# Dense attention of both request groups as one unrolled sequence, with hi and lo of q stacked on the partitions

## The chip, the cores and the metric

The kernel runs on one core of one Trainium2 chip. Times are device microseconds (us) of a whole execution. TensorE is written PE, its weight loads PEld, VectorE DVE, ScalarE ACT, GpSimd POOL; SyncE (SP) issues nearly all DMAs here. The kernel before took 4413.96 us (median of 3 runs, 4412.61 to 4430.58).

## The reference

Two layers of a hybrid encoder are applied to a prompt of 1024 rows and a sample of 256 rows, with shared weights. What matters here is the dense differential attention of four heads. Each head has two components c of q and k, 64 wide, and one v, 128 wide:

```python
def one_block(qblk):                      # 128 queries, all keys
    s = jnp.einsum('bqhcd,bkhcd->bhcqk', qblk, k).astype(jnp.float32) * scale
    p = jax.nn.softmax(s, axis=-1)
    a = p[:, :, 0] - lam * p[:, :, 1]
    return jnp.einsum('bhqk,bkhe->bqhe', a.astype(v.dtype), v)
```

`scale` is 1/8, and `lam` is a number computed from four short vectors of the layer. Around it stand the projection with rotary embedding (ahead), a sliding-window attention, the output projection, a routed mixture of 16 experts and a gated embedding (behind).

## The kernel before, in words

The program is a loop over the two layers, and in it one stage after the other, each a block in which all engines start together and at whose end all have finished. `stage_project` writes q and k, turned, to `qkT` in DRAM and v to `v`. Then `stage_dense` (L406) is called twice, for the prompt (S = 1024) and for the sample (S = 256), then `stage_window`, and then the rest.

A step n of `stage_dense` is one head h and one tile t of 128 queries: 8 tiles per head for the prompt, 2 for the sample. A score of full precision is made of three passes of PE (`split_matmul`, L107 to L109): q_hi·k_hi, q_hi·k_lo, q_lo·k_hi, where hi is the value rounded to the format fp32r and lo what the rounding left. Component 0 lies on partitions 0 to 63 and component 1 on 64 to 127, so each pass uses 64 rows of the array, and a step has 2 components x 2 chunks of 512 keys x 3 passes = 12 passes (6 of 256 keys for the sample).

Per step: PE scores one component; DVE takes the row maximum (L562) and a small product with -scale (L564); ACT takes the exponential with the row's sum (L537). DVE then makes 1/sum (L587), a coefficient (L589) and e0 + coef·e1 (L591, "combine"). PE turns the 128 x 1024 result in eight blocks (L620), ACT copies them to SBUF (L529), PE multiplies them with v (L633, two f32 matmuls in the trace for each block), and DVE scales the result into `mix` (L579). The orders are fixed in the code: PE does in turn scores(n, 0), turn(n-2), scores(n, 1), value(n-2). The score tile `ps_s` holds one step for each component, so scores(n, c) wait for the exponential of step n-1.

At each new head, K is loaded to `k_raw`, then ACT rounds it (`k_hi`, L522) once all scores of the head before are done (`scored`, L521), DVE makes `k_lo` (L570), and only then PE may go on (`k_split`, L611). q is split for each tile (L514, L557). The steps of the prompt are a loop over heads with eight steps written out in it; those of the sample are written out.

## Time and profile before

| | |
|---|---|
| median of 3 runs | 4413.96 us (4412.61 to 4430.58) |
| profiled execution: its own time, first to last instruction (span) | 4417.6 us |
| PE busy | 4010.8 us, 91% |
| PEld busy | 3525.3 us, 80% |
| DVE busy | 1454.2 us, 33% |
| ACT busy | 1082.8 us, 25% |
| POOL busy | 181.2 us, 4% |
| mean granted clock of PE | 0.903 of full speed |
| prompt and sample stages, layer 0 | 339.9 to 633.4 us of the span |
| the same, layer 1 | 2547.1 to 2847.1 us |

The profiled execution is known by its span alone, which is 3.6 us above the median of the runs. A granted clock of 1.0 is 2.4 GHz and of 0.5 is 1.2 GHz; a value between them is a mean over a stretch that had both. A matmul's own duration holds its way through the array, and matmuls are pipelined, so the distance from one start to the next tells what it costs in a stream. "Idle before" is time in which the engine had nothing, and the arrow behind it names what ended it. In this view of groups, `d_st` is the tile of small columns (maxima, sums, coefficients).

### The profile page before, as it was taken

The page shows a single profiled execution, that of the slowest core. Times are in us where ns is not written, and L with a number is a line of the kernel's source. Part 1 is how long each engine was busy: PE and PEld are TensorE (multiplying, and loading weights), DVE is VectorE, ACT ScalarE, POOL GpSimd, SP SyncE. Part 2 cuts the span into 40 slices and gives each one's busy share as a digit, 9 for nine tenths or more (in the row PEclk, how much of TensorE's full clock was granted, in tenths as well). Part 3 has the DMA queues.
Part 4 walks back from the last instruction along what each step waited for, and adds up shares of the span by engine and source line. Part 5 has one row for each costly group of instructions (what it writes and reads, how often), then busy time and mean ns, then how long its engine had stood idle before and what let it go on. Part 6 is the DMA issues. An engine that isn't in the chain of part 4 may idle for free. (4 is left out here: it accounts for less than half of the span.)

```text
span 4417.6 us, 62566 instructions
## 1 busy us (share of the span) xinstructions
PE 4010.8 (91%) x23812; PEld 3525.3 (80%) x23812; DVE 1454.2 (33%) x2818; ACT 1082.8 (25%) x2072; POOL 181.2 (4%) x274
## 2 busy tenths in 40 slices
PE   5997969989799999997969979699887999999979
PEld 4886748776699999997758867478757999999977
DVE  4555653345300000001455556433452000000013
ACT  3224433423100000001432244344221000000014
POOL 0000000000001111110000000000000100011100
PEclk9997966689899999998989978666988999999989
DMA  5211020022687778775341110100217777777843
GB/s 174 65 57 45 19 55 16 27 87 84 210 244 243 242 244 247 243 242 166 110 135 65 59 44 18 40 31 27 101 69 246 240 238 243 242 242 242 248 147 111
DMA packets 552885, 619.35 MB, mean 140 GB/s; under 512 B 27760, under 2 KB 515312, under 8 KB 552688
## 3 DMA queue, kind: packets, MB, share of 16 engines
q1 hardware_dynamic: 540480, 575.87, 40.6%
q0 software_dynamic: 12288, 41.95, 4.2%
q8 instruction: 70, 1.15, 0.1%
q14 instruction: 47, 0.39, 0.0%
HBM read 541.73 MB, written 81.26 MB: 141 GB/s over the span
## 5 line engine op out<-in xcount | busy, mean ns | idle before, releaser
L1425 PE MATMUL e_ps_w<-e_xt,e_w 128*128 128x160 f32 x8192 | 1126.9, 300 | 1.2 <-ACT e_xt L1317 1.2
L1425 PEld LDWEIGHTS e_ps_w<-e_xt,e_w 128*128 128x128 f32 x8192 | 1118.4, 191 | 2.2 <-issue 1.4
L1425 PE MATMUL e_ps_w<-e_hid,e_w 128*128 128x160 f32 x4096 | 580.2, 300 | 0.0
L1425 PEld LDWEIGHTS e_ps_w<-e_hid,e_w 128*128 128x128 f32 x4096 | 560.8, 190 | 2.0
L1369 DVE TENSOR_TENSOR e_hid<-e_ps_w,e_gate 128x320 f32<-128x320 f32 x128 | 63.0, 492 | 930.0 <-PE e_ps_w L1425 930.0
L107 PE MATMUL p_ps_mm<-p_w_hi,p_ht_hi 128*128 128x512 f32 (+1 forms) x800 | 308.0, 385 | 32.6 <-DVE p_w_lo L307 20.2
L1356 DVE TENSOR_SCALAR e_yp<-e_ps_y,vals 128x256 f32<-128x256 f32 x128 | 61.9, 484 | 735.8 <-PE e_ps_y L1401 735.8
L109 PE MATMUL p_ps_mm<-p_w_hi,p_ht_lo 128*128 128x512 f32 (+1 forms) x800 | 299.7, 375 | 0.0
L108 PE MATMUL p_ps_mm<-p_w_lo,p_ht_hi 128*128 128x512 f32 (+1 forms) x800 | 299.2, 374 | 0.0
L1333 ACT ACTIVATE e_gate<-e_ps_w 128x320 f32<-128x320 f32 x128 | 55.9, 437 | 923.7 <-PE e_ps_w L1425 923.7
L107 PE MATMUL d_ps_s<-d_k_hi,d_q_hi 64*128 64x512 f32 (+1 forms) x288 | 142.3, 505 | 93.1 <-DVE d_q_lo L557 78.3
L1340 ACT ACTIVATE e_yt<-e_ps_w 128x320 f32<-128x320 f32 x128 | 55.9, 437 | 661.7 <-PE e_ps_w L1425 661.7
L562 DVE TENSOR_REDUCE d_st<-d_ps_s 128x1 f32<-128x1024 f32 (+1 forms) x160 | 169.9, 1062 | 141.5 <-PE d_ps_s L109 141.5
L107 PEld LDWEIGHTS p_ps_mm<-p_w_hi,p_ht_hi 128*128 128x128 f32 x800 | 153.9, 192 | 60.9 <-DVE p_w_lo L307 22.0
L537 ACT ACTIVATE d_e<-d_ps_s,d_st 128x1024 f32<-128x1024 f32 (+1 forms) x160 | 157.3, 983 | 162.6 <-DVE d_st L564 162.6
L872 PEld LDWEIGHTS w_ps_o<-w_v,w_at 128*128 128x128 f32 x960 | 179.3, 290 | 16.3 <-issue 8.7
L872 PE MATMUL w_ps_o<-w_v,w_at 128*128 (+1 forms) x960 | 186.3, 381 | 6.2 <-ACT w_at L771 6.2
L633 PEld LDWEIGHTS d_ps_o<-d_v,d_at 128*128 128x128 f32 x1088 | 147.8, 217 | 36.9 <-issue 26.8
L109 PEld LDWEIGHTS p_ps_mm<-p_w_hi,p_ht_lo 128*128 128x128 f32 x800 | 153.6, 192 | 27.4
L108 PEld LDWEIGHTS p_ps_mm<-p_w_lo,p_ht_hi 128*128 128x128 f32 x800 | 154.2, 193 | 24.4
L633 PE MATMUL d_ps_o<-d_v,d_at 128*128 (+1 forms) x1088 | 165.4, 310 | 7.5 <-ACT d_at L529 7.5
L107 PEld LDWEIGHTS d_ps_s<-d_k_hi,d_q_hi 64*128 64x128 f32 x288 | 61.5, 217 | 131.2 <-DVE d_k_lo L570 62.0
(191 smaller groups left out, 5453.0 us busy)
## 6 DMA issues: line engine op xcount, KB each, us to landing
e_w<-in_w_gate_e SPq DMA_DIRECT2D x128, 1024.0 KB, 5.2
e_w<-in_w_up_e SPq DMA_DIRECT2D x128, 1024.0 KB, 6.5
e_w<-in_w_down_e SPq DMA_DIRECT2D x128, 1024.0 KB, 5.3
p_w_raw<-in_w_in SPq DMA_DIRECT2D x18, 1024.0 KB, 5.4
qkT<-p_qk_st SPq DMA_DIRECT2D x60, 256.0 KB, 2.3
p_x<-y SPq DMA_DIRECT2D x20, 512.0 KB, 3.6
m_x<-y SPq DMA_DIRECT2D x20, 512.0 KB, 4.0
y<-m_x SPq DMA_DIRECT2D x20, 512.0 KB, 2.6
```

The source lines that it names most:

```text
L107: pe.matmul(out, a[0], b[0], start=first, stop=False)
L108: pe.matmul(out, a[0], b[1], start=False, stop=False)
L109: return pe.matmul(out, a[1], b[0], start=False, stop=last)
L537: act.activation(e[:, b, c, :], ps_s[:, c, 0:S], ACT.Exp, bias=neg_max(b)[:, c:c + 1], scale=SCALE, accum_out=sums(b)[:, c:c + 1]).then_in ...
L562: ch.link(dve.tensor_reduce(mx(b)[:, c:c + 1], ps_s[:, c, 0:S], AX_X, ALU.max))
L633: mm = pe.matmul(ps_o[:, tb % 2, 0:P], at[:, k, :], v[:, hb, k, :] if isinstance(hb, int) else v[:, bass.ds(hb, 1), k, :].squeeze(1), star ...
L872: mm = pe.matmul(ps_o[:, g, :], at[:, k, g, :], v[:, bass.ds(fb + k, 1), n * HD:(n + 1) * HD].squeeze(1), start=k == 0, stop=k == 2)
L1333: act.activation(gate[:], out, ACT.Silu).then_inc(silu_done, 1)
L1340: act.activation(yt[:, q % 2], out, ACT.Copy).then_inc(yt_done, 1)
L1356: dve.tensor_scalar(yp[:, c], ps_y[:, q % 2, 0:CH], io["vals"][:, 0, bass.ds(e, 1)], None, ALU.mult)
L1369: dve.tensor_tensor(hid[:, 2 * q:2 * q + 2, :], ps_w[:, (2 * q + 1) % 4, 0:B2 * SLOTS].rearrange("p (k t) -> p k t", k=B2), gate[:], ALU.m ...
L1425: mm = pe.matmul(ps_w[:, s % 4, m * SLOTS:(m + 1) * SLOTS], w[:, s % RING, k, m * P:(m + 1) * P], (xt if s < 8 else hid)[:, k, :], start=k ...
```

## The change

`stage_dense` and its two calls go; one `stage_attend` (L386 of the changed kernel) takes their place, and nothing else changes.

- The steps of both request groups are one list: 8 of the sample, then 32 of the prompt, all written out in the program. `groups` are the (request group, head) pairs; `chunks` are runs of up to four query tiles.
- `q_two` has q_hi of a component on partitions 0 to 63 and q_lo on 64 to 127 (both already times scale); `k_raw` holds each component's K on both halves, so `k_hi` and `k_lo` do too. A score is q_two·k_hi + q_two·k_lo: two passes of 128 rows, 8 passes per prompt step. Each q and K is read from DRAM twice.
- `k_hi` and `k_lo` have two buffers, and the next head's K is split while this head runs, component by component (ACT `k_turn` at steps 2 and 3 of a prompt head, DVE one step later; at steps 0 and 1 of a sample head). `k_raw` has one buffer: its next load waits for `k_lo_done`.
- q is split for four tiles at once (two for the sample), one chunk ahead (`q_turn`).
- The scaling into `mix` moves from DVE to ACT (L514 of the changed kernel); DVE's product with -scale goes (the maximum is negated by the instruction that takes it).
- The value products follow one step later and are cut in two halves. ACT's and PE's orders are those shown in the diff. `at` and the small columns get more buffers. v of the prompt is one load of 2 MB, v of the sample one of 0.5 MB.

```diff
+        at_c = {2 + lag: (0,), 3 + lag: (1,)} if S == PROMPT else {lag: (0, 1)}
...
+                load_q(0)
+                load_k(0)
...
+                load_q(1)
+                load_k(1)
+                sp.dma_start(v_s[:], io["v"][PROMPT:ROWS, 0:DA_HEADS * P].rearrange("(k p) d -> p k d", p=P)).then_inc(v_loaded[PROMPT], 16)
+                for n in range(N):
+                    off, S, h, t, g, j = steps[n]
+                    if chunks[j][4] == n and j + 2 < len(chunks):
+                        load_q(j + 2)
+                    if groups[g][3] == n and g and g + 1 < len(groups):
+                        load_k(g + 1)
+                    if n == 1:
+                        sp.dma_start(v_p[:], io["v"][0:PROMPT, 0:DA_HEADS * P].rearrange("(k p) d -> p k d", p=P)).then_inc(v_loaded[0], 16)
...
             @block.scalar
+                for n in range(N + 4):
+                    if 1 <= n <= N:
+                        exponent(n - 1, 1)
+                    if 2 <= n < N + 2:
+                        act.wait_ge(turned, n - 1)
+                        if n >= 4:
+                            act.wait_ge(valued, n - 3)
+                        act.activation(at[:, n % 2, 0:kb, :], ps_t[:, 0:kb, :], ACT.Copy).then_inc(at_done, 1)
+                    if n < N:
+                        exponent(n, 0)
+                    if n >= 4:
+                        store(n - 4)
+                    if n < N:
+                        for g, c in k_turn(n, 0):
+                            split_k(g, c)
+                        j = q_turn(n, 0)
+                        if j is not None:
+                            split_q(j)
...
             @block.vector
+                for n in range(N + 1):
+                    if n < N:
+                        maximum(n, 0)
+                    if n >= 1:
...
+                        dve.scalar_tensor_tensor(e[:, m % 2, 0, 0:S], e[:, m % 2, 1, 0:S], coef[:, b:b + 1], e[:, m % 2, 0, 0:S], ALU.mult, ALU.add).then_inc(combined, 1)
+                    if n < N:
+                        j = q_turn(n, 1)
+                        if j is not None:
+                            split_q(j)
+                        maximum(n, 1)
+                        for g, c in k_turn(n, 1):
+                            split_k(g, c)
...
             @block.tensor
-                        mm = split_matmul(pe, ps_s[:, c, c0:c0 + CW], (q_hi[rows, b, :], q_lo[rows, b, :]), (k_hi[rows, c0:c0 + CW], k_lo[rows, c0:c0 + CW]))
+                        pe.matmul(ps_s[:, c, c0:c0 + cw], q, k_hi[:, g % 2, c, c0:c0 + cw], start=True, stop=False)
+                        mm = pe.matmul(ps_s[:, c, c0:c0 + cw], q, k_lo[:, g % 2, c, c0:c0 + cw], start=False, stop=True)
...
+                for n in range(N + 3):
+                    if n < N:
+                        scores(n, 0)
+                    if 2 <= n < N + 2:
+                        turn(n - 2)
+                    if n >= 3:
+                        value(n - 3, 0)
+                    if n < N:
+                        scores(n, 1)
+                    if n >= 3:
+                        value(n - 3, 1)
...
-                        stage_dense(nc, sem, layer, io, 0, PROMPT)
-                        stage_dense(nc, sem, layer, io, PROMPT, SAMPLE)
+                        stage_attend(nc, sem, layer, io)
```

On PE, in the middle of a prompt head, a turn, the passes of one component and the value products stood like this before (`d_ps_s` are scores, `d_ps_t` the turned blocks, `d_ps_o` the products with v):

```order
L620 MATMUL d_ps_t<-ident,d_e 128x128 x8
L107 MATMUL d_ps_s<-d_k_hi,d_q_hi 128x512
L108 MATMUL d_ps_s<-d_k_lo,d_q_hi 128x512
L109 MATMUL d_ps_s<-d_k_hi,d_q_lo 128x512
L107 MATMUL d_ps_s<-d_k_hi,d_q_hi 128x512
L108 MATMUL d_ps_s<-d_k_lo,d_q_hi 128x512
L109 MATMUL d_ps_s<-d_k_hi,d_q_lo 128x512
L633 MATMUL d_ps_o<-d_v,d_at 128x128 x8
```

In the changed kernel the same place reads:

```order
L620 MATMUL d_ps_t<-ident,d_e 128x128 x8
L633 MATMUL d_ps_o<-d_v_p,d_at 128x128 x4
L610 MATMUL d_ps_s<-d_k_hi,d_q_two 128x512
L611 MATMUL d_ps_s<-d_k_lo,d_q_two 128x512
L610 MATMUL d_ps_s<-d_k_hi,d_q_two 128x512
L611 MATMUL d_ps_s<-d_k_lo,d_q_two 128x512
L633 MATMUL d_ps_o<-d_v_p,d_at 128x128 x4
```

Six passes became four, and half of the value products moved to directly behind the turn.

On ACT, the first rows of a prompt head before are the split of K and of two tiles of q, with the exponentials behind them:

```order
L522 ACTIVATE d_k_hi<-d_k_raw 128x1024
L510 ISA
L513 REGISTER_ALU
L514 ACTIVATE d_q_hi<-d_q_raw 128x128
L513 ISA
L514 ACTIVATE d_q_hi<-d_q_raw 128x128
L528 REGISTER_ALU
L529 ACTIVATE d_at<-d_ps_t 128x1024
L532 REGISTER_ALU
L537 ACTIVATE d_e,d_st<-d_ps_s,d_st 128x1024
```

In the changed kernel the split of the next head's K (L492) stands between steps in the middle of a head, behind the exponential of component 0 and the store:

```order
L508 ACTIVATE d_e,d_sums<-d_ps_s,d_neg_max 128x1024
L514 ACTIVATE mix<-d_ps_o,d_inv 128x128
L492 ACTIVATE d_k_hi<-d_k_raw 128x1024
L508 ACTIVATE d_e,d_sums<-d_ps_s,d_neg_max 128x1024
L529 ACTIVATE d_at<-d_ps_t 128x1024
L508 ACTIVATE d_e,d_sums<-d_ps_s,d_neg_max 128x1024
L514 ACTIVATE mix<-d_ps_o,d_inv 128x128
L492 ACTIVATE d_k_hi<-d_k_raw 128x1024
```

What is queued behind a late K on ACT is thus the exponential of component 1, and no head begins with a split.

On SP, the loads at the start of the changed stage, behind those of lambda (`d_v_s` and `d_v_p` are v of the sample and of the prompt):

```order
L466 DMA d_q_raw<-qkT 64x2x256 x2
L458 DMA d_k_raw<-qkT 64x2x256 x2
L475 DMA d_v_s<-v 128x2x512
L466 DMA d_q_raw<-qkT 64x2x256 x2
L483 DMA d_v_p<-v 128x8x512
L466 DMA d_q_raw<-qkT 64x2x256 x2
L458 DMA d_k_raw<-qkT 64x2x256 x2
L466 DMA d_q_raw<-qkT 64x2x512 x2
```

The 2 MB of the prompt's v now stand ahead of the third head's K, and the smaller K of the sample come first.

## Rows read from the trace of the kernel before

**Rows 1.** The stretches of the dense stages (us, busy time and count by engine, PEclk, DMA share, GB/s).

```profile
350.40:373.10 22.70, 19.50 (x61) 14.56 (x61) 11.84 (x21) 8.73 (x16) 0.00 (x0) 0.50 0.24 62
440.00:560.00 120.00, 111.73 (x598) 86.19 (x598) 83.25 (x153) 60.91 (x104) 0.00 (x0) 0.91 0.06 18
350.40:588.80 238.40, 219.63 (x1152) 169.93 (x1152) 158.75 (x290) 115.23 (x193) 0.00 (x0) 0.88 0.07 20
588.80:633.40 44.60, 27.90 (x96) 20.46 (x96) 22.00 (x81) 14.46 (x53) 0.00 (x0) 0.53 0.14 39
2547.10:2847.10 300.00, 252.78 (x1248) 194.33 (x1248) 183.32 (x378) 132.54 (x251) 0.63 (x3) 0.80 0.10 28
```

**Rows 2.** Timeline of TensorE, one prompt step (start us, us, engine, line, operation).

```profile
442.71 2.05 PE L633 MATMUL d_ps_o<-d_v,d_at 128*128 x16
444.70 0.49 PE L107 MATMUL d_ps_s<-d_k_hi,d_q_hi 64*128 64x512 f32 x1
...
445.96 0.39 PE L109 MATMUL d_ps_s<-d_k_hi,d_q_lo 64*128 64x512 f32 x1
446.28 1.09 PE L620 MATMUL d_ps_t<-ident,d_e 128*128 128x128 f32 x8
447.30 0.50 PE L107 MATMUL d_ps_s<-d_k_hi,d_q_hi 64*128 64x512 f32 x1
...
448.88 2.05 PE L633 MATMUL d_ps_o<-d_v,d_at 128*128 x16
```

**Rows 3.** Timeline of TensorE, projection stage, passes of full height.

```profile
331.07 0.39 PE L108 MATMUL p_ps_mm<-p_w_lo,p_ht_hi 128*128 128x512 f32 x1
331.29 0.40 PE L109 MATMUL p_ps_mm<-p_w_hi,p_ht_lo 128*128 128x512 f32 x1
```

**Rows 4.** Groups of instructions, shapes apart (busy us, mean ns, idle before).

```profile
L562 DVE TENSOR_REDUCE d_st<-d_ps_s 128x1 f32<-128x1024 f32 x128 | 156.4, 1222 | 123.5 <-PE d_ps_s L109 123.5
...
L537 ACT ACTIVATE d_e<-d_ps_s,d_st 128x1024 f32<-128x1024 f32 x128 | 142.2, 1111 | 141.2 <-DVE d_st L564 141.2
...
L591 DVE SCALAR_TENSOR_TENSOR d_e<-d_e,d_st 128x1024 f32<-128x1024 f32 x64 | 82.2, 1285 | 2.3
...
L529 ACT ACTIVATE d_at<-d_ps_t 128x1024 f32<-128x1024 f32 x64 | 65.6, 1026 | 107.8 <-PE d_ps_t L620 107.8
...
L514 ACT ACTIVATE d_q_hi<-d_q_raw 128x128 fp32r<-128x128 f32 x80 | 22.2, 297 | 0.0
...
L570 DVE TENSOR_TENSOR d_k_lo<-d_k_raw,d_k_hi 128x1024 fp32r<-128x1024 f32 x8 | 9.8, 1225 | 15.3 <-ACT d_k_hi L522 15.3
...
L522 ACT ACTIVATE d_k_hi<-d_k_raw 128x1024 fp32r<-128x1024 f32 x8 | 8.4, 1048 | 1.1 <-DMA d_k_raw<-qkT 1.1
```

**Rows 5.** Timeline of VectorE, inside one prompt step.

```profile
448.40 0.17 DVE L587 RECIPROCAL d_st<-d_st 128x2 f32<-128x2 f32 x1
...
448.86 1.28 DVE L591 SCALAR_TENSOR_TENSOR d_e<-d_e,d_st 128x1024 f32<-128x1024 f32 x1
450.06 1.22 DVE L562 TENSOR_REDUCE d_st<-d_ps_s 128x1 f32<-128x1024 f32 x1
```

**Rows 6.** Timeline of TensorE, head 1 to head 2 of the prompt.

```profile
467.40 0.49 PE L107 MATMUL d_ps_s<-d_k_hi,d_q_hi 64*128 64x512 f32 x1 [4.13 <-DVE d_q_lo L557]
...
474.07 3.78 PE L633 MATMUL d_ps_o<-d_v,d_at 128*128 x16
```

**Rows 7.** Timeline of TensorE, first prompt step.

```profile
350.42 0.76 PE L107 MATMUL d_ps_s<-d_k_hi,d_q_hi 64*128 64x512 f32 x1 [15.21 <-DVE d_q_lo L557]
...
353.29 0.62 PE L108 MATMUL d_ps_s<-d_k_lo,d_q_hi 64*128 64x512 f32 x1
353.72 0.62 PE L109 MATMUL d_ps_s<-d_k_hi,d_q_lo 64*128 64x512 f32 x1
```

**Rows 8.** DMA issues (line or tile, count, KB each, median us to landing).

```profile
p_w_raw<-in_w_in SPq DMA_DIRECT2D x18, 1024.0 KB, 5.4
...
d_k_raw<-qkT SPq DMA_DIRECT2D x8, 128.0 KB, 2.1
```

More of the change, by code:

```diff
@@ L403, in _, with stage_attend @@
                 tiles(pe, tile)
-def stage_dense(nc, sem, layer, io, off, S):
-    T, KB = S // P, S // P
-    N = DA_HEADS * T
-    CW = min(S, BANK)
-    tag = f"d{off}_"
+def stage_attend(nc, sem, layer, io):
+    SETS = ((PROMPT, SAMPLE), (0, PROMPT))
+    QT = 4
+    steps, groups, chunks = [], [], []
+    for off, S in SETS:
+        for h in range(DA_HEADS):
+            groups.append((off, S, h, len(steps)))
+            for t in range(S // P):
+                if t % QT == 0:
+                    chunks.append((off, h, t, min(QT, S // P), len(steps)))
+                steps.append((off, S, h, t, len(groups) - 1, len(chunks) - 1))
+    N = len(steps)
@@ L457, in coef @@
-        def coef(b):
-            return st[:, 16 + b:17 + b]
-        def steps(eng, step):
-            if T % 2 or DA_HEADS * T <= 8:
-                for n in range(N + 3):
-                    step(n // T, n % T, n, lambda k, n=n: 0 <= n - k < N)
-                return
-            for t in range(T):
-                step(0, t, t, lambda k, t=t: t - k >= 0)
-            with eng.Fori(1, DA_HEADS) as h:
-                for t in range(T):
-                    step(h, t, h * T + t, lambda k: True)
-            for t in range(3):
-                step(DA_HEADS, t, N + t, lambda k, t=t: t - k < 0)
@@ L479, in stage_dense, with q_turn @@
+        def q_turn(n, lag):
+            j = steps[n][5]
+            when = lag + 1 if chunks[j][3] == QT else lag
+            return j + 1 if n - chunks[j][4] == when and j + 1 < len(chunks) else None
         with nc.Block() as block:
@@ L491, in step @@
-                def step(h, t, n, on):
-                    if on(0) and t == 0:
-                        sp.wait_ge(k_split, h)
-                        sp.dma_start(k_raw[:], io["qkT"][bass.ds(h + 4, 1), :, off:off + S].squeeze(0)).then_inc(k_loaded, 16)
-                    if on(0):
-                        load_q(h, t, n)
-                    if isinstance(n, int) and n == 1:
-                        for k in range(KB):
-                            sp.dma_start(v[:, :, k, :], io["v"][off + k * P:off + (k + 1) * P, 0:DA_HEADS * P].rearrange("p (h d) -> p h d", d=P)).then_inc(v_loaded, 16)
@@ new lines, in exponent @@
+                def exponent(n, c):
+                    S = steps[n][1]
+                    act.wait_ge(max_done[c], n + 1)
+                    if c == 0 and n >= 2:
+                        act.wait_ge(turned, n - 1)
+                    if n >= 4:
+                        act.wait_ge(combined, n - 3)
+                    act.activation(e[:, n % 2, c, 0:S], ps_s[:, c, 0:S], ACT.Exp, bias=neg_max[:, n % 2, c:c + 1],
+                                   accum_out=sums[:, n % 4, c:c + 1]).then_inc(exp_done[c], 1)
@@ L544, in _, with maximum @@
+                def maximum(n, c):
+                    dve.wait_ge(scored[c], n + 1)
+                    if n >= 2:
+                        dve.wait_ge(exp_done[c], n - 1)
+                    dve.tensor_reduce(neg_max[:, n % 2, c:c + 1], ps_s[:, c, 0:steps[n][1]], AX_X, ALU.max, negate=True).then_inc(max_done[c], 1)
+                split_q(0)
+                for c in range(2):
+                    split_k(0, c)
                 dve.wait_ge(lam_loaded, 64)
@@ new lines, in turn, with value @@
+                def turn(n):
+                    kb = steps[n][1] // P
+                    pe.wait_ge(combined, n + 1)
+                    if n >= 1:
+                        pe.wait_ge(at_done, n)
+                    for k in range(kb):
+                        mm = pe.transpose(ps_t[:, k, :], e[:, n % 2, 0, k * P:(k + 1) * P], io["ident"][:])
+                    mm.then_inc(turned, 1)
+                def value(n, half):
+                    off, S, h, *_ = steps[n]
+                    kb = S // P
+                    v = v_p if off == 0 else v_s
+                    if half == 0:
+                        pe.wait_ge(v_loaded[off], 16)
+                        pe.wait_ge(at_done, n + 1)
+                        if n >= 2:
+                            pe.wait_ge(stored, n - 1)
+                    for k in range(half * kb // 2, (half + 1) * kb // 2):
+                        mm = pe.matmul(ps_o[:, n % 2, 0:P], at[:, n % 2, k, :], v[:, k, h * P:(h + 1) * P], start=k == 0, stop=k == kb - 1)
+                    if half:
+                        mm.then_inc(valued, 1)
```

220 lines of the change are left out of this document (92 added, 128 removed).

## The prediction

> **What bounds the kernel now.** I read the granted clock and the span first, then the busy slices of the page (PE at 91%, DMA full only in the expert stage), then the stretches of the dense stages, then the timeline of one prompt step, the groups of instructions and the waits at a head's start. The chain of waits of the page follows only the last microseconds, in another stage, and says nothing here. The prompt's 32 steps and the sample's 8 take 238.4 and 44.6 us in layer 0, and with the start 293.5 us (339.9 to 633.4); layer 1 takes 300.0 us [rows 1]. Nothing outside these stages is touched, so the whole change is worth what these two stretches of some 594 us give.
>
> In the middle of a prompt head PE sets the pace. One step goes from value product to value product in 448.88 - 442.71 = 6.17 us, and PE has work in all of it but for three short gaps [rows 2]. It consists of the value products 1.99 us (442.71 to 444.70), two groups of six passes at 1.58 us (444.70 to 446.28), and the turn at 1.02 us (446.28 to 447.30). In such a group the passes stand 0.23 us apart, the first 0.33. DVE and ACT are busy for 83.3 and 60.9 of 120 us there [rows 1].
>
> At each new head this breaks. PE stands still for 4.13 us until K and q are split, and then runs at the lower level of the clock, 1.2 GHz: 3.78 us for value products that took 2.05 [rows 6, 2]. So 32 steps at 6.17 us would be 197.4 us, and 238.4 are spent; the other 41.0 us are one slow start, three head changes and the way out. The sample's stage is granted 0.53 [rows 1].
>
> **The passes.** The change leaves 8 of 12 passes in a prompt step, two fewer per component. A pass of full height shows 331.29 - 331.07 = 0.22 us from start to start, with 128 rows, like the ones of 64 rows [rows 3, 2]. So each component saves 2 x 0.23 = 0.46 us, and the PE time of a step falls from 6.17 to 6.17 - 0.92 = 5.25 us. Turn and value products are as many as before; the cut into halves adds no wait, since the second half has the same inputs as the first. Price of a full-height pass: at least 0.22, and at most 0.43, if it went as slowly as one at 1.2 GHz [rows 7]; I take 0.23, since the full-height row is the operation itself.
>
> One thing speaks against the stacking. In the very first step, where nothing stands between the components, 12 passes start between 350.42 and 353.72, 0.30 us apart in the mean, though single ones follow each other at 0.43 there: passes of component 0 and 1 ran side by side [rows 7]. In the middle of a head they do not, because a turn or the value products stand between the two groups [rows 2]. So the side-by-side passes are worth about 12 x 0.13 = 1.6 us in a first step, and the changed step has only 8 x 0.43 = 3.4 us of passes in place of the 3.7 there: nothing is lost. The Trainium skill, TensorE: Matmul & The Clock Gate, section Part 3, states the rule behind it: operands sliced to distinct row groups let matmuls of small K run concurrently, which full height gives up. If that had held in each step, the six passes per component would already be hidden in part and the gain would shrink toward the 4326 us of rival (a); the trace agrees with the rule in the first step alone.
>
> **Do DVE and ACT hold 5.25 us?** DVE per step: two maxima of 1.22, from 1/sum to combine 448.86 - 448.40 = 0.46, combine 1.20 to the next start: 4.1 us [rows 4, 5]. To it come the splits: per head of eight steps two of K, 1.23 each, and two of q, 64 x 1024 by the instruction of L591, 1.28 each: 0.63 per step, together 4.7. ACT: two exponentials with their sums, 1.2 each, the copy 1.03, the store of 128 x 128 about 0.3 (L514 has that size), and four copies of 1.05 per head, 0.5 per step: 4.2 us [rows 4]. Both lie under 5.25. The tightest ring is exponential of component 1, 1/sum and combine, maximum of component 1, exponential again: 1.2 + 0.5 + 1.2 + 1.25 + 0.2 for two hand-overs = 4.35 us, and 5.6 in the two steps of a head where DVE splits q in between. The delay of 0.4 is taken up, as PE's next pass for that component comes half a step after the exponential. K's low part follows the maximum and pushes the next one by about 0.3, against some 0.8 us that PE has between an exponential's end and its own need. I put 0.1 us for each of the 16 steps with a split: 1.6 per layer. Bounds for the step: 5.2 (one hand-over gap less) and 5.6 (the ring).
>
> **Head changes.** They go: K of the next head is split three steps ahead, and its load of 1 MB (about 5.4, as the weight load of that size [rows 8]) starts a head earlier. PE has no gap then, so the clock stays up after the first steps. Every stretch of the prompt in which PE worked on without a gap was at 2.4 GHz after at most three steps: 0.50 up to 373.1, 0.91 over 440 to 560 with one head change inside [rows 1].
>
> **The lead-in with the sample.** K and q of the first head are small (2.1 us to landing [rows 8]) and go ahead of lambda's loads: first pass near 345, lambda ready near 348.5, where it was 350.4. Then each sample head waits for its K: `k_raw` has one buffer, so load (2.9 us with the issues) comes after the low part of the head before; then two copies and the q split on ACT (1.3), the exponential of component 1 behind them (0.7), the passes at half clock and the maximum, DVE's q and K splits: 2.8. That is 7.7 us per head, hardly less than the 8.8 us that a head took before. The 2 MB of v, issued near 348, stand ahead of K of the third head: twice 4.2 us and more by the rate of the weight load, so it lands near 359.5 and 2 us are lost. The first prompt K is 1 MB with 0.5 MB of q ahead, and its copies are full size: 13 us from the last sample split. In sum 354.5, 364.3, 372.0, 387: the first prompt pass comes at 387, 47.1 us after the stage's start. Bounds: 38 (loads hidden, 3 us a step) and 60 (each load 2 to 3 us later than here).
>
> **The sum, layer 0.** Lead-in 47.1; the first four prompt steps at low clock with a filling pipeline, 23 (before: 350.4 to 373.1 = 22.7, as there [rows 1]); 27 steps of 5.25 = 141.8; from the last step's first pass to the last store 13.5 (3.1 to the second component, 1.1 passes, 0.4, maximum, exponential, combine 4.1, turn and copy 2.3, value 2.1, store 0.4); slips 1.6. Together 227.0 against 293.5: 66.5 less. Layer 1: the same 227.0 against 300.0: 73.0 less. 4417.6 - 139.5 = 4278.1 us of span; the runs' median lies 3.6 below the profiled span, so 4274.5 us.
>
> **Rivals.** (a) PE is not what sets the step: exponential, combine and maximum hand over so slowly that it stays at 6.17 us. For it: ACT waits for L564 in nearly each step [rows 4]; against it: the ring of 4.35. Only the boundaries gain then: 28 steps x 0.92 x 2 = 51.5 less gain, 4326. (b) The loads of the lead-in stay exposed, at its upper bound: 2 x 13 us, 4300. For it: one buffer for `k_raw`, 2 MB ahead of it. (c) Slower than before: PE stays at 1.2 GHz through the prompt. At that level a step's PE work is 8 x 0.43 + 0.2 + 2.0 (the turn's 1.02 doubled) + 3.8 = 9.4 us [rows 6, 7], so 32 x 9.4 = 301, with 47 and 17 around it 365: 68 us more per layer, 4551. It begins to lose once some 18 of the 28 steady steps run so (4.15 us each against 73). For it: turns and value products become a larger share of PE's time. Against it: steps with the same turns rose to 2.4 GHz and stayed [rows 1]. The Trainium skill, TensorE: Matmul & The Clock Gate, Part 4, has it that transposes do not count as PE-busy in the same way, which would favour (c). (d) The stacked pass costs 0.43, the other bound: a step of 5.25 + 8 x 0.20 = 6.85, 4274.5 + 2 x 31 x 1.6 = 4374; the row of full height speaks against it.
>
> **How the numbers follow.** Forecast 0.62 (its own range 4252 to 4298), (a) 0.11, (b) 0.17, (c) 0.05, (d) 0.03, the rest 0.02 for something unnamed on either side. The lower end: 2 x 9 for a hidden lead-in and some for a shorter step, 4250. The upper end takes in (b) and (a): 4330. A measurement of this kernel tells a change of about 0.5%, 22 us. Faster by more than that holds in all but (c) and part of the rest: 0.94; within it 0.01; slower 0.05.
>
> **What would show it.** Right: a prompt step of 5.2 to 5.3 us from value to value, PE without gaps at head changes, a granted clock of 1.0 from the fourth prompt step to the end of the stage, the first prompt pass 47 us after the stage's start, ACT idle before the splits of K for the sample, and a stage of about 227 us. Wrong: PE waiting for `d_e` in each step (a), a first prompt pass after 400 (b), 0.5 in the prompt's stretch (c), passes more than 0.3 apart (d).

## The result, and the profile after

The changed kernel took 4247.56 us (median of 4 runs, 4236.22 to 4262.98), the one before on the same chip 4413.28 us (4 runs, 4411.02 to 4430.58). The ratio is 0.963 with a 95% interval of 0.959 to 0.967. That is 27 us less than the 4274.5 us forecast and 2.4 us below the lower end of the range. (Of all runs below, one lies more than 1.5% above the fastest of its kernel, 4285.96 us with K's subtraction on POOL; it counts in that kernel's median and not in its ratio.)

| | after |
|---|---|
| profiled execution (span) | 4234.5 us |
| PE busy | 3829.2 us, 90% |
| PEld busy | 3426.0 us, 81% |
| DVE busy | 1417.4 us, 33% |
| ACT busy | 1111.2 us, 26% |
| POOL busy | 181.2 us, 4% |
| mean granted clock of PE | 0.921 of full speed |
| prompt and sample stage, layer 0 | 341.3 to 557.0 us: 215.7 |
| the same, layer 1 | 2455.4 to 2671.3 us: 215.9 |

The stretches of the dense stage after, cut where the prediction's sum is cut (us, busy time and count by engine, PEclk, DMA share, GB/s). They answer to [rows 1].

```profile
341.25:393.63 52.38, 16.84 (x64) 14.17 (x64) 21.76 (x57) 20.32 (x59) 0.00 (x0) 0.54 0.51 134
393.63:413.19 19.56, 16.97 (x80) 13.82 (x81) 16.62 (x22) 13.51 (x25) 0.00 (x0) 0.84 0.45 106
413.19:543.29 130.10, 125.95 (x866) 112.86 (x865) 120.52 (x148) 105.55 (x174) 0.00 (x0) 1.00 0.15 33
543.29:557.00 13.71, 12.08 (x99) 11.30 (x97) 6.31 (x9) 7.97 (x14) 0.04 (x1) 1.00 0.01 1
2455.40:2671.30 215.90, 171.21 (x1104) 151.63 (x1104) 165.18 (x233) 147.24 (x270) 0.00 (x0) 0.88 0.26 62
```

The granted clock is 0.54 in the lead-in with the sample, 0.84 in the first four prompt steps and 1.00 from there to the end, where the prompt before had 0.88 and the sample 0.53. Against the forecast, by the terms of its sum:

| term, layer 0 (us) | forecast | after |
|---|---|---|
| lead-in | 47.1 | 52.4 |
| first four prompt steps | 23 | 19.6 |
| 27 steps, slips included | 143.4 | 130.1 |
| tail | 13.5 | 13.7 |
| stage | 227.0 | 215.7 |

The two stages gave 77.8 and 84.1 us, 161.9 together, where 139.5 were forecast. The stretch of layer 1 before, 2547.1 to 2847.1, ends some 0.7 us late: the stage's last instruction ends at 2846.19, and the 0.63 us of POOL in it belong to the next stage. The true gain of that layer is about 83.5 us; the distance from the forecast, 161.9 - 139.5 = 22.4 us, stays, as both use the same 300.0. The medians differ by 165.7.

One steady prompt step, timeline of PE after (start us, us, engine, line, operation). It answers to [rows 2].

```profile
439.44 1.06 PE L633 MATMUL d_ps_o<-d_v_p,d_at 128*128 128x128 f32 x8
440.26 0.48 PE L610 MATMUL d_ps_s<-d_k_hi,d_q_two 128*128 128x512 f32 x1
440.57 0.40 PE L611 MATMUL d_ps_s<-d_k_lo,d_q_two 128*128 128x512 f32 x1
...
441.26 1.05 PE L633 MATMUL d_ps_o<-d_v_p,d_at 128*128 128x128 f32 x8
442.07 0.48 PE L610 MATMUL d_ps_s<-d_k_hi,d_q_two 128*128 128x512 f32 x1
...
442.85 0.39 PE L611 MATMUL d_ps_s<-d_k_lo,d_q_two 128*128 128x512 f32 x1
443.08 1.03 PE L620 MATMUL d_ps_t<-ident,d_e 128*128 128x128 f32 x8
443.95 1.06 PE L633 MATMUL d_ps_o<-d_v_p,d_at 128*128 128x128 f32 x8
```

A step takes 443.95 - 439.44 = 4.51 us, not 5.25. Part by part, from one start to the next: the value products take 0.82 + 0.81 = 1.63 us (before 1.99), the two groups of four passes 1.00 and 1.01 (before six passes in 1.58; two of 0.23 fewer would be 1.12), and the turn 0.87 (before 1.02). Every part lost 0.11 to 0.36 us beyond the four passes that went. Together that is 0.74 us a step.

Not every step takes 4.51. The turns of a head of eight steps follow each other at 5.47, 4.51, 4.99, 4.80, 5.57, 4.51, 4.51 and 4.51 us: 38.9 for the head, 2.8 over eight times 4.51 (the expectations below round it to 39.0). Here is one of the long ones, first on PE:

```profile
487.32 1.06 PE L633 MATMUL d_ps_o<-d_v_p,d_at 128*128 128x128 f32 x8
488.90 0.47 PE L610 MATMUL d_ps_s<-d_k_hi,d_q_two 128*128 128x512 f32 x1 [0.53 <-ACT d_e L508]
```

The same step on DVE:

```profile
483.72 1.29 DVE L589 SCALAR_TENSOR_TENSOR d_e<-d_e,d_coef 128x1024 f32<-128x1024 f32 x1
485.04 1.22 DVE L554 SCALAR_TENSOR_TENSOR d_q_two<-d_q_raw,d_q_two 64x1024 fp32r<-64x1024 f32 x1
486.30 2.36 DVE L560 TENSOR_REDUCE d_neg_max<-d_ps_s 128x1 f32<-128x1024 f32 x2
```

DVE puts the split of q (485.04) between the combine and the maximum of component 1. Both maxima stand back to back behind it, the exponential comes late, and PE waits 0.53 us for it. Over the 27 steps DVE is busy 120.52 of 130.10 us. Head changes show nothing like the 4.13 us of [rows 6] any more.

### The profile page after: what moved, and what is told of

It is laid out like the page before. It is cut to its first block and busy times, and to the rows that moved or that the text cites. A ratio compares the mean times of both kernels' runs of the same rounds, so it can differ in the third digit from the quotient of the medians.

```text
span 4234.5 us, 61256 instructions
## 1 busy us (share of the span) xinstructions
PE 3829.2 (90%) x23524; PEld 3426.0 (81%) x23524; DVE 1417.4 (33%) x2528; ACT 1111.2 (26%) x2110; POOL 181.2 (4%) x274
## 3 DMA queue, kind: packets, MB, share of 16 engines
q8 instruction: 78, 1.28, 0.1%
## 5 line engine op out<-in xcount | busy, mean ns | idle before, releaser
L610 PE MATMUL d_ps_s<-d_k_hi,d_q_two 128*128 128x512 f32 (+1 forms) x288 | 131.0, 455 | 94.5 <-ACT d_e L508 58.3
L883 PE MATMUL w_ps_o<-w_v,w_at 128*128 (+1 forms) x960 | 175.5, 365 | 6.2 <-ACT w_at L782 6.2
L883 PEld LDWEIGHTS w_ps_o<-w_v,w_at 128*128 128x128 f32 x960 | 168.6, 275 | 15.3 <-issue 7.7
L508 ACT ACTIVATE d_e<-d_ps_s,d_neg_max 128x1024 f32<-128x1024 f32 (+1 forms) x160 | 157.6, 985 | 71.6 <-DVE d_neg_max L560 70.6
L560 DVE TENSOR_REDUCE d_neg_max<-d_ps_s 128x1 f32<-128x1024 f32 (+1 forms) x160 | 167.6, 1060 | 25.2 <-PE d_ps_s L611 24.4
L610 PEld LDWEIGHTS d_ps_s<-d_k_hi,d_q_two 128*128 128x128 f32 x288 | 59.0, 205 | 113.3 <-issue 66.3
L633 PE MATMUL d_ps_o<-d_v_p,d_at 128*128 128x128 f32 x1024 | 133.7, 275 | 0.0
L633 PEld LDWEIGHTS d_ps_o<-d_v_p,d_at 128*128 128x128 f32 x1024 | 128.1, 191 | 5.0
```

The source lines that it names most:

```text
L508: act.activation(e[:, n % 2, c, 0:S], ps_s[:, c, 0:S], ACT.Exp, bias=neg_max[:, n % 2, c:c + 1], accum_out=sums[:, n % 4, c:c + 1]).then_i ...
L560: dve.tensor_reduce(neg_max[:, n % 2, c:c + 1], ps_s[:, c, 0:steps[n][1]], AX_X, ALU.max, negate=True).then_inc(max_done[c], 1)
L610: pe.matmul(ps_s[:, c, c0:c0 + cw], q, k_hi[:, g % 2, c, c0:c0 + cw], start=True, stop=False)
L633: mm = pe.matmul(ps_o[:, n % 2, 0:P], at[:, n % 2, k, :], v[:, k, h * P:(h + 1) * P], start=k == 0, stop=k == kb - 1)
L883: mm = pe.matmul(ps_o[:, g, :], at[:, k, g, :], v[:, bass.ds(fb + k, 1), n * HD:(n + 1) * HD].squeeze(1), start=k == 0, stop=k == 2)
```

## The experiments

The theory for the missing 0.74 us: PE pays for each change between operands of 64 rows and operands of 128 rows, because the weight load of the other height isn't drawn ahead. A step before has four such changes (turn to scores and back, value products to scores and back); full-height score passes have none. The rival: a full-height pass is cheaper in itself, or the halved value products pack better. Three kernels set height and number of passes apart. They have the order, loads and splits of the changed kernel, and serve to measure time: the products that they leave out or take twice change what is computed.

**Eight passes of 64 rows.** The lo part of q, on partitions 64 to 127, is left out of the product.

```diff
-                    q = q_two[:, j % 2, c, t0:t0 + P]
+                    q = q_two[0:HD, j % 2, c, t0:t0 + P]
...
-                        pe.matmul(..., q, k_hi[:, g % 2, ...
+                        pe.matmul(..., q, k_hi[0:HD, g % 2, ...
```

(and the same for `k_lo`)

> The changed kernel with its 8 passes per prompt step on 64 rows instead of 128 (the low part of q is left out of the scores; everything else, also the splits and the loads, stays). Theory H (each time PE goes from operands of 64 rows to operands of 128 rows or back, the weight load cannot be drawn ahead and some 0.19 us are lost; four such places in a step): the fastest step goes from 4.51 to 4.51 + 0.74 = 5.25 us, the prompt's four heads from 39.0 to about 42.5 us each, the program about 25 us longer than the changed one, some 4272. Rival R (the 0.19 us came from the waits of the old order or from the loop): step 4.51, head 39.0, no difference to 4248.

Measured: 4302.57 us (2 runs), ratio 0.976 (0.970 to 0.982). Every steady prompt step takes 5.25 us and such a head 42.0, as theory H has it; the stages take 238.9 and 235.3. The program took 30 us more than the 4272 expected. Part of this is in the start of the prompt: its first four steps take 28.2 and 26.6 us, where the changed kernel needs 19.6 and 18.9. Theory H says nothing of that.

**Twelve passes of 128 rows.** The product with `k_hi` is made twice.

```diff
                         pe.matmul(..., q, k_hi[:, g % 2, ...], start=True, stop=False)
+                        pe.matmul(..., q, k_hi[:, g % 2, ...], start=False, stop=False)
```

> The changed kernel with a third pass of full height in each score (the product with k_hi is taken twice): 12 passes per prompt step as in the kernel before, but of 128 rows. Both H and R: 4 x 0.23 = 0.92 us more on PE, fastest step 5.43 us. H and R differ from the forecast here, which had 6.17 for 12 passes. As PE is then slower than DVE and ACT, their slips should vanish and a head should take 8 x 5.43 = 43.4 us, the program about 35 us more than the changed one, some 4283.

Measured: 4281.00 us (2 runs), ratio 0.971 (0.965 to 0.976). Steps of 5.43 us in layer 0 and 5.41 in layer 1, stages 234.5 and 233.1. One step, from turn to turn:

```profile
442.01 1.03 PE L621 MATMUL d_ps_t<-ident,d_e 128*128 128x128 f32 x8
447.44 1.04 PE L621 MATMUL d_ps_t<-ident,d_e 128*128 128x128 f32 x8
```

**Twelve passes of 64 rows.** Both edits together.

> The changed kernel with three passes of 64 rows in each score (all on partitions 0 to 63, the low part of q left out): the same passes as the kernel before in the changed order of the engines. H: 5.43 + 0.74 = 6.17 us per step, a head of 49.4 us, as before. R: 5.43 and 43.4 us. If H holds, this is also what the order alone, without the stacking, gives: about 4272 + 2 x 29 x 0.92 = 4325 us.

Measured: 4354.45 us (2 runs), ratio 0.988 (0.982 to 0.993), again some 30 us more than expected. Steps of 6.16 us, stages 265.7 and 263.3. One step:

```profile
445.07 1.09 PE L621 MATMUL d_ps_t<-ident,d_e 128*128 128x128 f32 x8
451.23 1.09 PE L621 MATMUL d_ps_t<-ident,d_e 128*128 128x128 f32 x8
```

The four steps form a square (us a step):

| | 8 passes | 12 passes | per pass |
|---|---|---|---|
| 128 rows | 4.51 | 5.43 | 0.23 |
| 64 rows | 5.25 | 6.16 | 0.23 |
| for the height | 0.74 | 0.73 | |

A pass costs 0.23 us at either height; the height costs 0.74 us a step, whatever the number of passes. With 64 rows and 12 passes the step is that of the kernel before (6.17), though the value products come in two halves: the halving shows neither a cost nor a gain. Where the time goes is seen in the kernel with eight passes of 64 rows, on PE:

```profile
442.95 0.39 PE L611 MATMUL d_ps_s<-d_k_lo,d_q_two 64*128 64x512 f32 x1
443.27 1.16 PE L633 MATMUL d_ps_o<-d_v_p,d_at 128*128 128x128 f32 x8
444.36 0.50 PE L610 MATMUL d_ps_s<-d_k_hi,d_q_two 64*128 64x512 f32 x1
...
445.16 0.39 PE L611 MATMUL d_ps_s<-d_k_lo,d_q_two 64*128 64x512 f32 x1
445.49 1.09 PE L620 MATMUL d_ps_t<-ident,d_e 128*128 128x128 f32 x8
446.42 1.06 PE L633 MATMUL d_ps_o<-d_v_p,d_at 128*128 128x128 f32 x8
```

and in its weight loads:

```profile
443.27 0.97 PEld L633 LDWEIGHTS d_ps_o<-d_v_p,d_at 128*128 128x128 f32 x8 [0.36 <-issue]
444.36 0.18 PEld L610 LDWEIGHTS d_ps_s<-d_k_hi,d_q_two 64*128 64x128 f32 x1
445.48 0.86 PEld L620 LDWEIGHTS d_ps_t<-ident,d_e 128*128 128x128 f32 x8 [0.36 <-issue]
```

In the changed kernel, where all operands have 128 rows, the weight load behind a score pass begins 0.2 us ahead of its matmul:

```profile
441.04 1.08 PEld L633 LDWEIGHTS d_ps_o<-d_v_p,d_at 128*128 128x128 f32 x8
442.04 0.19 PEld L610 LDWEIGHTS d_ps_s<-d_k_hi,d_q_two 128*128 128x128 f32 x1
```

There the value product starts at 441.26, 0.22 us behind its load. With 64 rows the load starts at 443.27, together with its matmul, and PEld has stood still for 0.36 us in which it waited for nothing that the profile shows. The value half that stands between two score groups takes 444.36 - 443.27 = 1.09 us instead of 0.81. The idle time of 0.35 to 0.37 us stands at all 97 changes from 64 to 128 rows in the steady steps of layer 0 of the two kernels with 64 rows. At a change to 64 rows the load starts together with its matmul, in the changed kernel at that place 0.03 us ahead. So the square ties the 0.74 us to the height, and the loads show it at the changes. The number of changes in a step was not varied; that the price goes by the change is argued from these rows. Why the load isn't drawn ahead no row shows.

The height also decides when the clock rises. The first 30 us of the prompt in layer 0, in two stretches each (columns as above), in the changed kernel and in the one with eight passes of 64 rows:

```profile
393.63:403.63 10.00, 9.18 (x32) 7.30 (x33) 7.65 (x11) 5.48 (x11) 0.00 (x0) 0.69 0.66 152
403.63:423.63 20.00, 18.02 (x118) 15.66 (x117) 19.26 (x24) 16.99 (x28) 0.00 (x0) 1.00 0.11 27
```

```profile
393.17:403.17 10.00, 10.00 (x25) 6.58 (x26) 6.35 (x10) 4.29 (x8) 0.00 (x0) 0.50 0.67 152
403.17:423.17 20.00, 20.00 (x61) 14.20 (x59) 12.48 (x14) 11.81 (x20) 0.00 (x0) 0.50 0.11 27
```

With 64 rows PE is busy throughout these 30 us and stays at 1.2 GHz; with 128 rows it is at 2.4 GHz in the second stretch. In all four kernels of the square and both layers it is alike: the first four prompt steps take 19.6 and 18.9 us with 8 passes of 128 rows, 21.3 and 20.6 with 12, but 28.2 and 26.6 with 8 passes of 64 rows, and 32.7 and 28.9 with 12.

The stages of the square also share out the gain. From the kernel before to the one with 12 passes of 64 rows, that is by everything in the change but the height and the number of passes, the two layers gain 64.5 us; by the height at 12 passes 61.4 more; by the four passes 36.0 more. At eight passes the height is worth 42.6, since other engines then hold the step.

The second question is the slips. With steps of 5.25 us or more the steady steps are all alike; the slips exist at 4.51 us alone, so they come from what another engine can deliver. Three kernels ask which.

**The q split behind the maximum of component 1 on DVE.**

```diff
+                        maximum(n, 1)
                         j = q_turn(n, 1)
                         if j is not None:
                             split_q(j)
-                        maximum(n, 1)
```

> The changed kernel with the low part of q made on DVE behind the maximum of component 1 instead of ahead of it. Theory D (the steps of 5.0 to 5.6 us are those in which DVE's split of q stands in the ring of exponential, combine and maximum): the two slips of 1.07 us per head shrink to what DVE's load asks, a head goes from 39.0 to about 37.9 us (DVE's own work is 4.1 + 0.63 = 4.73 us per step), the program 5 to 9 us less. Rival L (DVE's load alone sets the mean, wherever the split stands): a head stays at 38 to 39 us and the program within 3 us.

Measured: 4250.54 us, ratio 0.965 (0.960 to 0.970), stages 213.8 and 214.1. A head takes 38.25 us, its steps 4.60, 5.18, 5.04, 4.79, 4.71, 4.91, 4.51 and 4.51: the two slips of about 1 us are spread over their neighbours, and 0.6 us of 2.8 goes. That lies within rival L's 38 to 39 us, not at theory D's 37.9. The order of DVE's work matters a little; its amount stays.

**The prompt's K subtraction on POOL.** POOL does nothing in this stage.

```diff
                         for g, c in k_turn(n, 1):
-                            split_k(g, c)
+                            if groups[g][1] == SAMPLE:
+                                split_k(g, c)
...
+            @block.gpsimd
+            def _(pool):
+                for g, (off, S, h, _) in enumerate(groups):
+                    if S == PROMPT:
+                        for c in range(2):
...
+                            pool.tensor_tensor(k_lo[...], k_raw[...], k_hi[...].bitcast(F32), ALU.subtract)
```

> The changed kernel with the subtraction that makes the lo part of the prompt's K moved from VectorE to GpSimd, which does nothing in this stage. Theory D (a prompt step lasts 4.87 us in the mean, not TensorE's 4.51, because VectorE's 4.73 us a step, with the splits in it, and ScalarE behind it set the pace): VectorE loses two subtractions of about 1.2 us a head, the K part of the slip goes, a head of 8 steps takes 37.0 to 37.8 us instead of 39.0, stage 209 to 213 us, the program 6 to 12 us less. Rival L (the slips are those of a chain of waits from TensorE over VectorE to ScalarE and back, which the splits only touch): 38.5 us or more a head. Rival P (GpSimd and VectorE hold each other up, or GpSimd takes so long that the K comes late): more than 39.0 us a head, VectorE's combination longer than 1.2 us beside the subtraction.

Measured: 4243.02 us, ratio 0.959 (0.950 to 0.968), stages 214.4 and 214.9. A head takes 38.3 us, a little less than rival L allows and more than the 37.0 to 37.8 that theory D forecast; the stages miss D's 209 to 213 too. The slips of the K splits, 0.5 and 0.3 us, shrank to one of 0.34 us. There DVE's coefficient (L587) takes 0.99 us instead of 0.22; the next views show the like.

**Both splits of the prompt on POOL.** q's needs two operations there.

```diff
...
+                        pool.tensor_scalar(q_raw[HD:P, ...], q_raw[HD:P, ...], SCALE, None, ALU.mult)
...
+                        pool.tensor_tensor(low, q_raw[HD:P, ...], low.bitcast(F32), ALU.subtract)
...
```

> The changed kernel with both of the prompt's lo splits, K's and q's, moved from VectorE to GpSimd, which needs 2.36 us for one of K and two operations of about that for one of q. With K's alone moved, a head of 8 steps fell from 39.0 to 38.35 us: its slips of 0.50 and 0.28 us went but for 0.34, and the two slips of 0.97 us at the q splits stayed. Theory D (VectorE's 1.22 us q split, which stands between the combination and the second maximum, makes those two slips): they go or fall under 0.3 us each, a head takes 36.3 to 37.2 us, stage 205 to 210 us against 215.7, program 11 to 20 us less. Rival A (ScalarE's q split of about 1.1 us, which stays, makes them): 38.3 us a head, stage 214 us. Rival P (the q lo comes late from GpSimd, after some 5 us instead of 1.2): a head above 39.0.

Measured: 4235.47 us, ratio 0.959 (0.955 to 0.963), stages 213.4 and 212.6. A head takes 37.2 us, with six of eight steps at 4.51 (and one at 4.66): DVE's splits are the cause of the slips, and ScalarE's q split, which stayed, is not. The stage missed its range of 205 to 210 us all the same. POOL makes the first prompt head's lo parts more slowly than DVE did (2.4 us for one of K, and 2.8 + 2.4 for one of q, against about 1.2), and the first prompt pass came 56.5 us after the start instead of 52.4. That gives back in the lead-in 4.1 of the some 6 us that the prompt's heads gained. The one long step left in a head, 5.48 us, shows in the timeline of POOL

```profile
484.64 2.41 POOL L612 TENSOR_TENSOR d_q_two<-d_q_raw,d_q_two 64x1024 fp32r<-64x1024 f32 x1
487.13 2.37 POOL L621 TENSOR_TENSOR d_k_lo<-d_k_raw,d_k_hi 128x1024 fp32r<-128x1024 f32 x1
```

and in that of DVE:

```profile
483.26 0.22 DVE L587 SCALAR_TENSOR_TENSOR d_coef<-d_sums,d_lam,d_inv 128x1 f32<-128x1 f32 x1
...
486.43 1.23 DVE L560 TENSOR_REDUCE d_neg_max<-d_ps_s 128x1 f32<-128x1024 f32 x1 [0.49 <-PE d_ps_s L636]
487.57 0.15 DVE L585 RECIPROCAL d_inv<-d_sums 128x2 f32<-128x2 f32 x1
487.76 1.76 DVE L587 SCALAR_TENSOR_TENSOR d_coef<-d_sums,d_lam,d_inv 128x1 f32<-128x1 f32 x1
489.55 1.28 DVE L589 SCALAR_TENSOR_TENSOR d_e<-d_e,d_coef 128x1024 f32<-128x1024 f32 x1
```

The coefficient, 0.22 us elsewhere, takes 1.76 and ends at 489.52, 0.02 us behind the end of POOL's subtraction at 489.50. Part of the rival P named for K's subtraction was right: DVE stands while POOL works, in this one operation. POOL's own 2.37 us are the same in all cases, so no row shows it held up by DVE.

The third question is the lead-in, 5.3 us longer than forecast. ACT's splits of K in the lead-in of the changed kernel:

```profile
353.04 0.72 ACT L492 ACTIVATE d_k_hi<-d_k_raw 128x256 fp32r<-128x256 f32 x2 [0.47 <-DMA d_k_raw<-qkT]
...
363.91 0.72 ACT L492 ACTIVATE d_k_hi<-d_k_raw 128x256 fp32r<-128x256 f32 x2 [4.35 <-DMA d_k_raw<-qkT]
...
373.05 0.72 ACT L492 ACTIVATE d_k_hi<-d_k_raw 128x256 fp32r<-128x256 f32 x2 [2.35 <-DMA d_k_raw<-qkT]
...
386.19 2.00 ACT L492 ACTIVATE d_k_hi<-d_k_raw 128x1024 fp32r<-128x1024 f32 x2 [6.38 <-DMA d_k_raw<-qkT]
```

and SP's issues of v, of the third sample head's K and of the first prompt head's:

```profile
351.06 0.40 SPq L483 DMA_DIRECT2D d_v_p<-v  x1
...
357.83 1.26 SPq L458 DMA_DIRECT2D d_k_raw<-qkT  x2
...
377.81 1.26 SPq L458 DMA_DIRECT2D d_k_raw<-qkT  x2
```

**v later.** The 2 MB load of v is issued at step 6 instead of 1.

```diff
-                    if n == 1:
+                    if n == 6:
```

> The changed kernel with the v load of the prompt (2 MB) issued five sample steps later, so that it no longer goes ahead of the third sample head's K. Theory X (the lead-in is bound by SyncE's one queue and the bytes ahead of each K; in the changed kernel ScalarE waits 0.47, 4.35, 2.35 and 6.38 us for the four K loads after the first): the 4.35 us wait shrinks to some 2, the 6.38 us one stays or grows since v's bytes now stand nearer to it; the first prompt pass comes 1 to 3 us sooner than the changed kernel's 52.4 and 53.2 us, the dense stages are 213 to 215 us instead of 215.7 and 215.9. Rival Y (the lead-in is bound by the chain of small steps itself, the waits for K merely sit in it): no change, 215.7.

Measured: 4244.89 us, ratio 0.963 (0.956 to 0.969); by this total alone it can't be told from the changed kernel. The first prompt pass comes 49.5 and 49.1 us after the start, the stages take 212.3 and 211.9. ScalarE's wait for the third sample head's K is 1.73 us instead of 4.35, and the last one stays (6.57 us, before 6.38). The stages gain 3.4 and 4.0 us, a little more than theory X forecast.

**The prompt first.**

```diff
-    SETS = ((PROMPT, SAMPLE), (0, PROMPT))
+    SETS = ((0, PROMPT), (PROMPT, SAMPLE))
```

> The changed kernel with the prompt's heads ahead of the sample's heads. The 1 MB K load of the first prompt head stands at the very start, the sample's steps and their K changes at the end, each ahead of their use by a prompt head's 39 us. Theory X (K loads that come late are what makes the lead-in 52 us long; without them it is about 8 sample steps at 2.6 to 3 us): first prompt pass about 11 us after the stage's start, 32 steps at 4.8, tail of sample steps with no K wait, stage 204 to 208 us against 215.7, per layer 8 to 12 us less. The clock may be at its lower level for the first prompt steps (no work ahead of them): up to 8 us back. Rival Y (the sample's heads cost their chain of small operations wherever they stand): stage 213 to 217 us.

Measured: 4238.08 us, ratio 0.962 (0.955 to 0.968), stages 203.2 and 204.7, the first prompt pass 12.5 us after the start. The stages are 12.5 and 11.2 us shorter, at the upper end of theory X's 8 to 12, and near the 14.3 us in all for which ACT waited for K in the old lead-in. Something new is exposed: the prompt's v now lands behind the first value products that need it. PE waits for it 1.76 us in layer 0 and 4.00 in layer 1:

```profile
2473.03 2.07 PE L633 MATMUL d_ps_o<-d_v_p,d_at 128*128 128x128 f32 x8 [4.00 <-DMA d_v_p<-v]
```

Behind this wait the granted clock is 0.50 again for the next 5 us. So more is to be had here; no kernel tried it. A second buffer for `k_raw` under the old order gave no time: with it SBUF has 2496 bytes a partition left where `at` needs 8192.

**Combinations**, with six runs each, beside the changed kernel itself. First the prompt ahead and both splits on POOL:

> The prompt's heads ahead of the sample's and both of the prompt's lo splits on GpSimd: the two edits are independent by theory X and D together. Stage with the prompt first alone 203.2 and 204.7 us; with D's saving of 1.8 to 2.7 us a head over 3 and a half heads: 195 to 199 us, the program 4200 to 4225 us. If the q slips are ScalarE's (rival A): 202 to 204 us, 4235.

Measured: 4221.02 us (6 runs, 4202.11 to 4233.73), ratio 0.954 (0.950 to 0.958), as expected; the stage of layer 1 is 0.7 us above its range. Its stages (columns as above):

```profile
340.50:536.00 195.50, 166.05 (x1104) 147.84 (x1104) 154.52 (x220) 147.62 (x270) 51.59 (x21) 0.92 0.27 69
2430.40:2630.10 199.70, 167.38 (x1104) 148.96 (x1104) 154.44 (x220) 147.59 (x270) 51.56 (x20) 0.91 0.27 67
```

Its steady steps are 4.51 us but for one of 5.48 and one of 4.66 in each of the two middle heads. POOL's slower split no longer stands in a lead-in, since DVE still makes the first head's.

**The prompt first, the q split behind the maximum:**

> The prompt's heads ahead of the sample's and the q split behind the second maximum on VectorE. Both alone gave 203.2 and 213.8 us for the first layer's stage (the changed kernel 215.7). By additive gains 201 to 203 us, the program within 10 us of the prompt-first kernel's, 4225 to 4240 us; a loss would say that the order of the heads and the place of the q split interact.

Measured: 4232.51 us (4219.21 to 4249.94), ratio 0.957 (0.953 to 0.961), stages 199.1 and 201.9. Expected were 201 to 203, so the gains add up, in layer 0 with 1.9 us more than that.

**The changed kernel again:**

> The changed kernel itself once more, beside the others on the same chip. If the dense stage is set by its own chain and not by chance, it takes 215.7 us in both layers within 0.5, with the same steps of 4.51 to 5.58 us; the window stage, whose code is the same in both kernels, took 218.7 to 250.4 us in the runs so far, and moves again. Program 4235 to 4265 us, median near 4247.

Measured: 4255.23 us (4242.40 to 4264.99), ratio 0.961 (0.958 to 0.965), stages 215.1 and 215.1, 0.6 and 0.8 us less than in the first profile. The runs of the kernel with the prompt first and POOL all lie below every run of this one: 4221.02 is 34 us better than the changed kernel on the same chip, and the best of all versions run.

This repetition explains another difference. Its profiled span was 4263.3 us against 4234.5, with dense stages alike within 1 us. The windowed attention, whose code is the same in all these kernels, is where they part. The stretch of it in layer 1 of the changed kernel, in layer 1 of its repetition, and in layer 0 of the kernel before:

```profile
2675.00:2912.00 237.00, 213.91 (x1120) 172.16 (x1120) 91.68 (x213) 102.62 (x229) 0.00 (x0) 0.72 0.15 41
```

```profile
2675.00:2942.00 267.00, 245.91 (x1122) 195.74 (x1123) 92.30 (x213) 102.77 (x229) 0.00 (x0) 0.62 0.12 35
```

```profile
640.00:905.00 265.00, 245.49 (x1120) 195.34 (x1120) 91.91 (x213) 103.07 (x229) 0.00 (x0) 0.62 0.12 33
```

Same 1120 matmuls (two of the 1122 are the next stage's), busy times of DVE and ACT within 1%, but 0.72 of the clock in one and 0.62 in the others. From first to last matmul this stage took 218.7 to 250.4 us over the profiles of this study. So single profiled spans of this kernel carry up to some 30 us per layer that belong to no change. The spans of before and after differ by 183.1 us; 29.2 of these came from the windowed stages (250.3 and 230.7 us before, 233.1 and 218.7 after), the stages behind gave some 7 back, and 161.3 are the change's (161.9 with the late end named above).

## Why the prediction was right or wrong

The direction was right. The head changes lost their gap, and the stacked pass cost 0.23 us, as [rows 3] had it. PE bounds the shortest step, as forecast, but not every step.

**The step that failed** is "the PE time of a step falls from 6.17 to 6.17 - 0.92 = 5.25 us". It took the passes that go out of the step and left the rest at its old size. The kernel with eight passes of 64 rows is the kernel that this sentence describes, and it runs at exactly 5.25. Full height also takes away the changes of height, 0.74 us a step. The rows held the sign of it: the first score pass came 1.02 us behind a turn of eight, and the value products took 1.99 us [rows 2], while the prediction named "three short gaps" there and did not ask what made them. Its lower bound of 5.2 allowed 0.05 for all of them. Over 27 steps and two layers 0.74 is 40 us. DVE gave back 0.31 of it (4.82 in the mean): 27 x 0.43 and the 1.6 us of slips make, within rounding, the 13.3 us a layer by which the 27 steps came out shorter.

**Do DVE and ACT hold it?** At 5.25 yes, and without any slip: the 1.6 us a layer put down for slips are zero there. At 4.51 no, as a head's 2.8 us show. The prediction counted 4.7 us of DVE work a step. That figure binds once PE needs 4.51, and with the splits on POOL six of eight steps fell to 4.51.

**Lead-in: right in its mechanism, 5.3 us too short.** Counted from the stage's start, the passes that open the second, third and fourth sample head and the first prompt head were put at 14.6, 24.4, 32.1 and 47.1 us. They came at 16.2, 27.1, 36.2 and 52.4, some 1.3 us later at each head. v landed 11.4 us after its issue, near 362.5 and not 359.5. Each issue on SP cost 0.62 us in the new form, 1.25 a pair. The last term was 13 us from the last sample split to the first prompt pass. It took 8.4 us from the issue to the landing (377.81 to 386.19), and 7.4 more to the pass, since the copies of K and q and an exponential on ACT and then the lo parts of q and K on DVE stand in one row. This is rival (b) at 40% of its 13 us a layer. The kernel with v later shows that the 2 MB ahead of K cost 3.4 and 4.0 us of stage time, where the prediction put 2.

**First four prompt steps, 19.6 instead of 23.** The clock rose sooner: 0.84 over these steps, where the first steps before had 0.50 [rows 1]. This is the height a second time. The prediction took the 22.7 us of before over and gave the rise of the clock to PE's working without a gap, after "at most three steps", though rows 1 have four slow ones. With 64 rows PE did work without a gap for 28.2 us, at 0.50, and the term would have been 28.2. Why the clock follows the height no row shows.

**The other rivals.** (a) fell: the ring did not hold the step at 6.17. (c) fell: 1.00 over the 27 steps, with turns of 0.87 us in steps of 4.51. The Trainium skill, TensorE: Matmul & The Clock Gate, Part 4, has it that transposes do not count as PE-busy in the same way; the clock of 1.00 in this stretch shows no effect of that. (d) fell: passes 0.23 apart.

With the measured stages in place of the forecast ones, 22.4 us less, the forecast would have been 4252, within the runs. That the total missed by so little is luck: the lead-in came 5.3 us a layer too long and hid part of the 13.3 and 3.4 us by which the steps were too short. How near the total lay to the range says little too, as a second set of runs of the same kernel has its median at 4255.23, above the lower end of 4250. The step does not depend on such chance: 4.51 us in both sets, against a lower bound of 5.2. That bound came from one gap, though every part beside the passes was a candidate.

## What to carry to other kernels

When a change makes all operands of a stream the same height, count the changes of height that go as well as the passes: here 0.74 us a step for four changes, against 0.92 for the four passes. Look at the first steps as well: with 64 rows the clock stayed at 1.2 GHz for 28 us of the prompt's start, with 128 rows for some 6. When the bounding engine's step shrinks by a quarter, ask at once whether the next engine's work, splits included, still fits into the new step, and move what doesn't to an idle engine. Short heads behind a single load buffer are a poor start: put last, behind heads long enough to hide their loads, they left the stage 12 us shorter.

## What the runs showed of the hardware

**Change of operand height.** Four changes between 64 and 128 rows cost 0.74 us a step: at each change to 128 rows the weight load starts with its matmul instead of some 0.2 us ahead, and PEld stands idle for 0.36 us before it.

**Height and clock.** With score passes of 64 rows the granted clock stayed at 0.50 for the first 28.2 us of the prompt in layer 0, with PE busy all the time; with the same passes of 128 rows it was at 1.00 from 10 us on. The kernels with 12 passes differ in the same way.

**DVE held by POOL.** In all 20 cases in three kernels in which the 128 x 1 coefficient (L587) started during POOL's K subtraction (two inputs, 2.37 us), it ended 0.02 us after it, up to 2.12 us long instead of 0.22. Beside POOL's multiplication of q by a number (one tensor input) it kept its 0.22 us in all but two of 30 cases, which took 0.4, and the maxima, which read PSUM, kept their 1.22 us beside all three. The Trainium skill, SBUF — State Buffer, section "SBUF: two separate sides", has it that a DVE operation with two SBUF inputs and a POOL operation that reads SBUF take one pair of ports in turn, for the whole instruction. The subtraction agrees, with 20 of 20 cases. The multiplication reads SBUF too, and it did not hold back the coefficient in 28 of 30 cases, nor the combine of 1.28 us that starts beside it; there the measurement decides.

**The clock of an untouched stage.** The windowed attention took 218.7 to 250.4 us with the same instructions; in the stretches shown the clock was 0.72 and 0.62. It decides more between two profiled spans than most edits of this study.
